# Down projections in Strassen's form: sums of weight blocks made ahead and kept in device memory, outer halves split early

### What does this kernel compute?

```python
D_MODEL, SEQ, D_FF = 1024, 512, 2816
# first block
f = (jax.nn.silu(h @ ffn_w_gate[l]) * (h @ ffn_w_up[l])) @ ffn_w_down[l]
x = x + rmsnorm(f, post_ffn_norm[l])
...
# layers of the second block, twice
def conv_ffn(x, w_up, conv_w, w_down):
    h = causal_dwconv_2(x @ w_up, conv_w)
    g, v = jnp.split(h, 2, axis=-1)
    return (jax.nn.silu(g) * v) @ w_down
...
f = conv_ffn(x, ffn_w_up[layer], ffn_conv_w[layer], ffn_w_down[layer])
x = layer_norm(ALPHA * x + f, ln_g[layer, 1], ln_b[layer, 1])
```

### What was edited?

All four weight sums (T1 to T4) of all 11 steps are made by GpSimd during the up projection: SyncE stages 1 MB of blocks in `extra0`, GpSimd makes four sums in place, one behind the other, and SyncE stores them to `w_sums` in device memory (`stage`, `weight_sums`, `store`), one step in two chunks of the up projection. The down projection loads the first block from the weights and the sums from `w_sums`. VectorE's T3 and GpSimd's T1, T2, T4 leave the down projection, and the two splits of 512 columns become one of 1024. The outer activation halves are split once for each step of 128 features, in place in `aR`, during the first part: ScalarE makes the high part of 768 columns, VectorE the low one; GpSimd's splits of the second part are gone. The order in which blocks lie in the weights and in `aR` changes with it, as does the order of the ring (`extra0` is now its fourth buffer).

```diff
+    w_sums = nc.dram_tensor("w_sums", (3, 11, 128, 2048), F32, kind="Internal").ap()
...
+        R.at = up(R.at)
+        outer_r = at("outer_r", R.at, [128, 11, 1536], F32R)
         aR = R("aR", [128, 11, 1536])
         extra1 = at("extra1", FT, [128, 2048])
-        raw_ring = [raw[1], raw[0], extra0, extra1]
+        raw_ring = [raw[1], raw[0], extra1, extra0]
...
-        B_RAW = (3, 0, 1, 2, 3, 2)
+        B_RAW = (3, 0, 1, 2, 3, 0, 1, 2, 3)
         raw_landed = (landed[1], landed[0], *landed_extra)
-        B_KS = ((1, 2), (3, 4), (5, 6), (7, 8), (9, 10), (0,), *((k,) for k in range(11)))
+        B_KS = ((0, 1), (2, 3), (4, 5), (6, 7), (8, 9), (10,), *((k,) for k in range(11)))
...
+        def outer(k):
+
+            return aR[:, k, 768:1536], outer_r[:, k, 0:768], outer_r[:, k, 768:1536]
...
-                first = {"P1": (2, 0, "w01"), "P5": (0, 1, "w01"), "P7": (3, 2, "w2"), "P6": (1, 3, "w3")}
-
...
                 def ready_b(v):
                     w.wait_ge(*dn.dve.at(n, "wlo", v))
-                    w.wait_ge(*dn.pool.at(n, "alo", v))
+                    w.wait_ge(*dn.dve.at(n, "blo", B_KS[v][-1]))
                 def part_b(v, p, kk, j, start, end):
-                    r, h = v % 4 // 2, 2 * (v % 2)
-                    a, b = (h + kk, h + kk) if p == "P4" else (h + 1, h) if p == "P2" else (h, h + 1)
-                    return product(p, j, r, a, b, start, end)
+                    b, a = {"P4": (kk, 2), "P2": (1, 1), "P3": (0, 0)}[p]
+                    ms, ns = slice(256 * a + 128 * j, 256 * a + 128 * j + 128), slice(512 * b, 512 * b + 512)
+                    _, hi, lo = outer(B_KS[v][kk])
+                    return three(ps[banks[p][j]][:, :], hi[:, ms], lo[:, ms], w_half(wH, v)[:, ns], w_half(wL, v)[:, ns], start, end)
...
                 w.wait_ge(*landed_a(n, q))
-                w.wait_ge(*dn.pool.at(n, "T1", q))
                 e.activation(wH[r][:, 0:1024], src[:, 0:1024], ACT.Copy).then_inc(*dn.act.one(n, "w01", q))
-                w.wait_ge(*dn.dve.at(n, "T3", q))
-                e.activation(wH[r][:, 1024:1536], src[:, 1536:2048], ACT.Copy).then_inc(*dn.act.one(n, "w2", q))
-                w.wait_ge(*dn.pool.at(n, "T2", q))
-                e.activation(wH[r][:, 1536:2048], store(q), ACT.Copy).then_inc(*dn.act.one(n, "w3", q))
+                e.activation(wH[r][:, 1024:2048], src[:, 1024:2048], ACT.Copy).then_inc(*dn.act.one(n, "w23", q))
+
+            def high_outer(n, k):
+                src, hi, _ = outer(k)
+                w.wait_ge(*dn.pool.at(n, "S4", k))
+                e.activation(hi, src, ACT.Copy).then_inc(*dn.act.one(n, "bhi", k))
             def high_b(n, v):
                 w.wait_ge(*half_free(n, v))
-                if v < 6:
-                    w.wait_ge(*dn.pool.at(n, "T4", B_KS[v][-1]))
-                else:
-                    w.wait_ge(*landed_b(n, B_KS[v][0]))
+                w.wait_ge(*landed_b(n, v))
                 e.activation(w_view(wH, v), w_source(v), ACT.Copy).then_inc(*dn.act.one(n, "whi", v))
-                if v >= 6:
-                    w.wait_ge(*dn.pool.at(n, "S4", B_KS[v][0]))
-                e.activation(a_view(agH, v), a_source(v), ACT.Copy).then_inc(*dn.act.one(n, "bhi", v))
             def down(n, turn_tile, finish):
                 for q in range(1, 11):
                     high_a(n, q)
+                    if q > 1:
+                        high_outer(n, q - 2)
                 high_b(n, 0)
+                high_b(n, 1)
                 for j in range(2):
                     w.wait_ge(*dn.pe.at(n, "P1", j))
                     e.activation(part(j, 0), q4v(ps[4 + j][:, :]), ACT.Copy).then_inc(*dn.act.one(n, "P1", j))
-                for v in range(1, 9):
+                high_outer(n, 9)
+                high_b(n, 2)
+                high_b(n, 3)
+                high_outer(n, 10)
+                for v in range(4, 9):
                     high_b(n, v)
                 finish(2)
                 high_b(n, 9)
...
-            def third_sum(n, q):
-
-                src = raw_a(q)
-                w.wait_ge(*landed_a(n, q))
-                e.tensor_tensor(src[:, 1536:2048], src[:, 1536:2048], src[:, 512:1024], ALU.subtract).then_inc(*dn.dve.one(n, "T3", q))
-
             def low_a(n, q):
                 r, src = (q + 1) % 2, raw_a(q)
                 w.wait_ge(*dn.act.at(n, "ahi", q))
                 e.tensor_tensor(agL[r][:, :], aR[:, q, 0:1024], agH[r][:, :].bitcast(F32), ALU.subtract).then_inc(*dn.dve.one(n, "alo", q))
-                for name, cs, part_of in (("w01", slice(0, 1024), src[:, 0:1024]), ("w2", slice(1024, 1536), src[:, 1536:2048]),
-                                          ("w3", slice(1536, 2048), store(q))):
+                for name, cs in (("w01", slice(0, 1024)), ("w23", slice(1024, 2048))):
                     w.wait_ge(*dn.act.at(n, name, q))
-                    e.tensor_tensor(wL[r][:, cs], part_of, wH[r][:, cs].bitcast(F32), ALU.subtract).then_inc(*dn.dve.one(n, name, q))
+                    e.tensor_tensor(wL[r][:, cs], src[:, cs], wH[r][:, cs].bitcast(F32), ALU.subtract).then_inc(*dn.dve.one(n, name, q))
+
+            def low_outer(n, k):
+                src, hi, lo = outer(k)
+                w.wait_ge(*dn.act.at(n, "bhi", k))
+                e.tensor_tensor(lo, src, hi.bitcast(F32), ALU.subtract).then_inc(*dn.dve.one(n, "blo", k))
             def low_b(n, v):
                 w.wait_ge(*dn.act.at(n, "whi", v))
...
-                    if m == 21:
-                        weight_sums(n, 0)
                     k = m % 11
                     w.wait_ge(*ffn.dve.at("a", c0 + m))
                     if m < 11:
-                        e.tensor_tensor(aR[:, k, 768:1024], aR[:, k, 512:768], aR[:, k, 768:1024], ALU.subtract).then_inc(*dn.pool.one(n, "S3", k))
+                        e.tensor_tensor(aR[:, k, 512:768], aR[:, k, 256:512], aR[:, k, 512:768], ALU.subtract).then_inc(*dn.pool.one(n, "S3", k))
                     else:
                         w.wait_ge(*dn.pool.at(n, "S3", k))
-                        e.tensor_tensor(aR[:, k, 256:512], aR[:, k, 1280:1536], aR[:, k, 768:1024], ALU.subtract).then_inc(*dn.pool.one(n, "S2", k))
+                        e.tensor_tensor(aR[:, k, 768:1024], aR[:, k, 1280:1536], aR[:, k, 512:768], ALU.subtract).then_inc(*dn.pool.one(n, "S2", k))
                         w.wait_ge(*dn.pool.at(n, "S2", k))
-                        e.tensor_tensor(aR[:, k, 0:256], aR[:, k, 256:512], aR[:, k, 512:768], ALU.add).then_inc(*dn.pool.one(n, "S1", k))
+                        e.tensor_tensor(aR[:, k, 0:256], aR[:, k, 768:1024], aR[:, k, 256:512], ALU.add).then_inc(*dn.pool.one(n, "S1", k))
+                    if m % 2:
+                        weight_sums(n, m // 2)
             def weight_sums(n, q):
-                src = raw_a(q)
-                w.wait_ge(*dn.dve.at(n, "T3", q))
-                if q:
-                    w.wait_ge(*dn.dve.at(n, "alo", q - 1))
-                e.tensor_tensor(store(q), src[:, 1536:2048], src[:, 0:512], ALU.add).then_inc(*dn.pool.one(n, "T2", q))
-                e.tensor_tensor(src[:, 512:1024], src[:, 512:1024], src[:, 0:512], ALU.subtract).then_inc(*dn.pool.one(n, "T1", q))
-
-            def fourth_sum(n, q):
-
-                w.wait_ge(*dn.dve.at(n, "w3", q))
-                w.wait_ge(*landed_a(n, q))
+                b11, b12, b22, b21 = (extra0[:, 512 * j:512 * j + 512] for j in range(4))
+                w.wait_ge(*D["staged"].at(n, q))
+                e.tensor_tensor(b22, b22, b12, ALU.subtract).then_inc(*dn.pool.one(n, "T3", q))
+                w.wait_ge(*dn.pool.at(n, "T3", q))
+                e.tensor_tensor(b12, b12, b11, ALU.subtract).then_inc(*dn.pool.one(n, "T1", q))
+                w.wait_ge(*dn.pool.at(n, "T1", q))
+                e.tensor_tensor(b11, b22, b11, ALU.add).then_inc(*dn.pool.one(n, "T2", q))
                 w.wait_ge(*dn.pool.at(n, "T2", q))
-                e.tensor_tensor(store(q), raw_a(q)[:, 1024:1536], store(q), ALU.subtract).then_inc(*dn.pool.one(n, "T4", q))
-
-            def low_b(n, v):
-                w.wait_ge(*dn.act.at(n, "bhi", v))
-                e.tensor_tensor(a_view(agL, v), a_source(v), a_view(agH, v).bitcast(F32), ALU.subtract).then_inc(*dn.pool.one(n, "alo", v))
+                e.tensor_tensor(b21, b21, b11, ALU.subtract).then_inc(*dn.pool.one(n, "T4", q))
             def down(n):
-                for q in range(1, 11):
-                    weight_sums(n, q)
-                    fourth_sum(n, q - 1)
-                fourth_sum(n, 10)
-
-                def outer_sum(ks):
-                    w.wait_ge(*dn.dve.at(n, "alo", ks[-1]))
-                    w.wait_ge(*dn.pool.at(n, "S1", ks[-1]))
-                    for k in ks:
-                        e.tensor_tensor(aR[:, k, 256:512], aR[:, k, 1024:1280], aR[:, k, 256:512], ALU.subtract).then_inc(*dn.pool.one(n, "S4", k))
+                for k in range(11):
```

(158 more changed lines are left out.)

### What does the profiler show before the change?

How to read it: one execution, slowest core, us unless ns; L and a number is a source line. 1 busy time by engine, 2 the same in 40 slices (tenths; PEclk the granted TensorE clock), 3 DMA queues, 4 the chain that set the end, 5 groups by cost and what they waited for, 6 DMA issues and landing times.

```text
span 1938.9 us, 23526 instructions
## 1 busy us (share of the span) xinstructions
PE 1816.4 (94%) x9552; PEld 1501.4 (77%) x9552; DVE 1213.7 (63%) x1625; ACT 813.0 (42%) x1331; POOL 730.8 (38%) x430
## 2 busy tenths in 40 slices
PE   7999989999987999999999999878999999998886
PEld 6789978888865778777898888666788888887665
DVE  5685635233369855784366656798663565565988
ACT  6664434222234643667434333344333244333442
POOL 1434522001257944220221123579402411233785
PEclk9999989999999999999999999999999999999999
DMA  5211032323233332110222322342323223223431
GB/s 196 80 62 45 8 144 75 117 95 122 90 141 133 106 126 88 66 44 1 87 72 102 101 95 94 145 152 91 97 93 122 88 87 107 89 97 120 152 109 54
DMA packets 33735, 188.83 MB, mean 97 GB/s; under 512 B 3618, under 2 KB 6730, under 8 KB 15450
## 3 DMA queue, kind: packets, MB, share of 16 engines
q1 hardware_dynamic: 33628, 187.34, 27.4%
HBM read 185.18 MB, written 3.68 MB: 97 GB/s over the span
## 4 chain that ended last, share of the span: by engine, by line
PE 74%; DVE 14%; POOL 9%; ACT 2%; issue 1%; DMA 1%; SPq 0%; POOLq 0%; ACTq 0%
PE ps L679 21%; PE ps L681 21%; PE ps L680 21%; DVE wL L2049 7%; POOL agL L2876 4%; DVE agL L2045 3%; POOL aR L2889 2%; PE ps L1286 2%; POOL x L2895 1%; POOL wL L2929 1%; PE ps L1253 1%; PE ps L1249 1%; PE ps L1271 1%; PE ps L759 1%; PE ps L886 1%
## 5 line engine op out<-in xcount | busy, mean ns | idle before, releaser
L679 PE MATMUL ps<-hH,wH 128*128 128x512 f32 (+1 forms) x1568 | 594.9, 379 | 4.4 <-DVE rows L2554 1.5
L681 PE MATMUL ps<-hH,wL 128*128 128x512 f32 (+1 forms) x1568 | 590.0, 376 | 0.0
L680 PE MATMUL ps<-hL,wH 128*128 128x512 f32 (+1 forms) x1568 | 589.9, 376 | 0.0
L2929 POOL TENSOR_TENSOR wL<-raw,wH 128x1024 fp32r<-128x1024 f32 (+2 forms) x86 | 207.3, 2433 | 451.3 <-ACT wH L1519 443.4
L679 PEld LDWEIGHTS ps<-hH,wH 128*128 128x128 f32 x1568 | 295.1, 188 | 59.4 <-DVE rows L2554 2.0
L681 PEld LDWEIGHTS ps<-hH,wL 128*128 128x128 f32 x1568 | 295.1, 188 | 54.3
L680 PEld LDWEIGHTS ps<-hL,wH 128*128 128x128 f32 x1568 | 295.3, 188 | 52.0
L1519 ACT ACTIVATE wH<-raw 128x1024 fp32r<-128x1024 f32 (+2 forms) x226 | 223.7, 1040 | 143.1 <-PE ps L681 140.0
L679 PE MATMUL ps<-wH,agH 128*128 128x512 f32 x462 | 192.6, 417 | 85.9 <-DVE wL L2049 52.6
L2700 DVE SCALAR_TENSOR_TENSOR ft<-ps,cols,ft 128x511 f32<-128x511 f32 (+1 forms) x176 | 131.8, 749 | 184.1 <-ACT ft L1947 181.0
L2125 DVE TENSOR_TENSOR wL<-raw,wH 128x1024 fp32r<-128x1024 f32 (+1 forms) x140 | 194.2, 1428 | 45.3 <-ACT wH L1519 45.3
(11 more groups left out here) (414 smaller groups left out, 2754.5 us busy)
## 6 DMA issues: line engine op xcount, KB each, us to landing
raw<-in_wbig SPq DMA_DIRECT2D x133, 1024.0 KB, 4.8
extra<-in_wbig SPq DMA_DIRECT2D x24, 1024.0 KB, 4.9
rows<-in_rows SPq DMA_DIRECT2D x12, 512.0 KB, 5.7
x<-in_x SPq DMA_DIRECT2D x8, 512.0 KB, 5.5
out<-x SPq DMA_DIRECT2D x4, 512.0 KB, 4.0
u_rows<-u_scratch SPq DMA_DIRECT2D x4, 384.0 KB
extra<-in_wbig SPq DMA_DIRECT2D x3, 512.0 KB, 3.7
raw<-in_wbig SPq DMA_DIRECT2D x2, 512.0 KB, 3.5
```

The costliest lines, as they stand in the source:

```text
L679: e.matmul(o, hi, m_hi, start=first, stop=False)
L680: e.matmul(o, hi, m_lo, start=False, stop=False)
L681: return e.matmul(o, lo, m_hi, start=False, stop=end)
L2929: e.tensor_tensor(wL[r][:, cs], raw[r][:, cs], wH[r][:, cs].bitcast(F32), ALU.subtract).then_inc(*low_pool.one(c, h))
```

### How long did it take before?

| | us |
|---|---|
| median of the runs | 1942.98 |
| the profiled execution's own time | 1940.74 |
| its span | 1938.9 |
| TensorE busy (9552 matmuls) | 1816.4 |
| VectorE busy | 1213.7 |
| ScalarE busy | 813.0 |
| GpSimd busy | 730.8 |
| one sum of 128x512 on GpSimd in 1080 to 1240 us (L2865 on raw, x2) | 1.27 |
| the same in 1220 to 1400 us (L2864, x10) | 1.96 |
| one 1 MB load of weights, median from issue to landing | 4.8 |

### What happened to the run time?

Change in run time: -3.6%.

The kernel takes 1872.26 us (four runs, 1869.87 to 1876.04) in place of 1942.59; the ratio is 0.9639, interval 0.9619 to 0.9659: 70 us faster. The forecast was 1883, with a range of 1862 to 1906. The profiled execution took 1870.28 us.

What follows compares the result with a forecast made beforehand. TensorE was taken to bound the kernel except in the down projections, paced by VectorE, then GpSimd's splits. 85 us lost, less 18 for a new wait and 7 at seams, gave 60 gained: 1883 us, range 1862 to 1906.

Steps and rivals of the forecast that it cites:

- VectorE's passes of 1024 columns: First part: 2.24 us beside busy GpSimd, 1.1 to 1.4 beside nearly idle; step costs VectorE 4.5 to 5.4, TensorE sets pace.
- the second part becomes TensorE's: Down projection's second part: it loses GpSimd's splits, whose wait was 21.5 us, and TensorE then sets the pace.
- The wait at the start: Start of the down projection: the 6.54 us wait for a load no longer holds up step 1.
- the new wait: Before step 3, whose buffer holds the last sums: ready at 21 to 23 us, wanted after 16 to 17; about 6 us each.
- The term for the sums: Within the delay of step 3: four last GpSimd sums of 1.3 to 1.9 us each.
- The loss before: Down projections before the change: first lasts 133 us against 104 at TensorE's pace; some 29 us lost, 85 in three.
- 18 + 7 = 25: Loss left after the change: 18 us for the wait ahead of step 3, 7 us at the stages' seams.
- the sum of 60 us: Whole kernel: 85 us lost, less 18 for the wait ahead of step 3, less 7 at the seams: 60 us gained.
- The up projection had room: Up projection: takes the added sums and 22 MB of traffic, as TensorE waits for nobody there.
- The feared blocking of SyncE's queue: Up projection: stores delay weights, 3 us in each of 33 chunk pairs, about 1980 us; slower had chance 0.04.

### Why was the prediction right, and where its sum was wrong?

**The main cause.** Each down projection has a first part, 11 steps of 24 matmuls for four of the seven block products, and a second part for the other three. Before, GpSimd's work set the pace of both, not TensorE. The three stages lasted 434.5 us, where 3 x 462 matmuls at TensorE's pace of 0.2267 us (24 in 5.44 us) take 314. The change takes GpSimd's weight sums out of the first part and its splits out of the second, and the stages last 364.7 us: these 69.8 us are the gain. Half of it (36.0 us) lies in the first parts, the other (33.8 us) in the second.

**First part: VectorE was slow because GpSimd worked beside it.** Forecast was that VectorE's passes of 1024 columns would fall from 2.24 to 1.1 to 1.4 us beside a nearly idle GpSimd, that a step would cost VectorE 4.5 to 5.4 us, and that TensorE would set the pace. Measured: passes of 1.2 to 1.5 us, 4.91 us of VectorE in a step, and steps of 5.44 us, TensorE's pace, against 7.37 before. Steps 3 to 10 give 33 of the 36 us. VectorE did not get less to do: its passes cover 3840 columns a step in place of 3584. With GpSimd passes on dead data put into the changed kernel, a step went back to 6.09 us (4.1 us of GpSimd in it) and 6.93 us (5.7 us), against 7.37 us before with 5.55 us, and the kernel to 1883.7 and 1908.9 us. So 1.49 of the 1.93 us of a step are shown to come from GpSimd's time; the other 0.44 us were not isolated.

**Second part: GpSimd's splits set the pace.** Forecast was that the second part becomes TensorE's when they are gone. It fell from 53.9, 62.5 and 65.5 us to 46.6, 51.8 and 49.7. With the low parts alone given back to GpSimd it took 56.1, 59.5 and 58.5 us, and the kernel 1896.9 us: 26 of the 34 us. The other 8 us were not isolated. The time at 1.2 GHz in the second parts fell with the waits, from 24 us to 3.

**The wait at the start: gone, as forecast.** Forecast was that step 1 is no longer held up by a load of 6.54 us. Before, step 0 lasted until step 1 could begin, 10.96, 15.05 and 15.06 us; after, 5.44, 6.39 and 6.39. That is 23 us, in three stages, which the new wait takes back: steps 0 to 2 took 83.1 us before and 80.0 after.

**The new wait: seen, but its price was too small.** Forecast was that step 3's weights come after 21 to 23 us, about 6 us late, as the last sums are made, stored and loaded only after the up projection. They came after 24.8 us (553.2 to 578.0), and TensorE idled 8.2, 9.3 and 9.9 us. The term for the sums was the mis-sized one: four at 1.3 to 1.9 us each were counted, and they took 2.2 us each, since they too stood beside VectorE's passes. The 2.5 us of splits between the load and step 3's first matmul (575.5 to 578.0) are not among its terms. And what follows idle time was left out: 23.8 us of the three first parts ran at 1.2 GHz (20.5 us before the change, so that nothing of this was won back), at which a matmul takes 0.43 us in place of 0.23. With the sums made two chunks earlier nothing ran at 1.2 GHz there, and the kernel took 1840.3 us in place of 1872.3: the wait costs 29 to 32 us. The first parts were 10.6, 11.3 and 12.0 us shorter without it, where 6 each were forecast.

**The loss before was too small too.** "Some 29 us are lost, 85 in three" took the first down projection for all three. The first lasted 136.1 us, the others 147.7 and 150.7: in them step 1 came 4 us later still, and the second part took 62.5 and 65.5 us in place of 53.9. The loss was 434.5 - 314 = 120 us. Left after the change are 364.7 - 314 = 51 us, where the forecast counted 18 + 7 = 25. Both terms were low, by 35 and by 26 us, and that they nearly cancelled was luck: so the sum of 60 us came out near the measured 70. The range held; the sum was better than its terms.

**The up projection had room**, as forecast: TensorE's stretch from the end of one down projection to the start of the next, 537.2 and 407.0 us before, 536.6 and 406.1 after, with 33 stores and 33 loads of 1 MB and all the sums added. The feared blocking of SyncE's queue did not come.

### What carries over to other kernels?

When VectorE paces a stage and GpSimd works beside it on the same on-chip memory, GpSimd's time costs VectorE: in these float32 subtractions of two operands in on-chip memory about half a microsecond for each microsecond. To move GpSimd's work under a stage that TensorE bounds can be worth more than to take passes from VectorE. Work that is made ahead through device memory has to be begun at least one full round of load, sums, store and load before its reader wants it. For the first down projection of the changed kernel the last round (step 10's load, sums and store, then step 3's load into the same buffer) was begun at 548.4 us, 21 us before TensorE wanted it (569.8), and took 30 us (to 578.0); begun at 537.4 us, 34 us ahead, it held up nothing, and the kernel took 1840 us in place of 1872. Read every instance of a repeated stage before one is multiplied by their number.

### What did the runs show of the hardware?

In these two-operand float32 passes VectorE and GpSimd do not slow each other evenly, they take turns by the instruction. In the kernel before (start, length, what; the last line is of the chain):

```profile
604.18 2.31 DVE L2045 TENSOR_TENSOR agL<-aR,agH 128x1024 fp32r<-128x1024 f32 x1
...
603.73 1.68 POOL L2872 TENSOR_TENSOR aR<-extra,aR 128x512 f32<-128x512 f32 x1 [0.63 <-DVE wL L2049]
...
561.18 1.14 DVE agL L2045
```

GpSimd's pass began first and ended at 605.41; VectorE's, issued at 604.18, ended at 606.49, 1.08 us later, about the 1.14 us that such a pass took at 561.18, where GpSimd stood idle. GpSimd is held up likewise: in the changed kernel its pass of 256 columns, which took 0.75 us at 554.14, took 1.65 us in each step behind VectorE's pass. The Trainium skill, page "SBUF — State Buffer", section "SBUF: two separate sides", says that VectorE's instructions with two inputs in SBUF and GpSimd's that read it exclude each other for a whole instruction, and that the loser waits. The traces agree: VectorE's pass ended one pass length (1.08 us) after GpSimd's. By the step times each further microsecond of GpSimd cost VectorE 0.48 us (4.91 to 6.09 us for 2.45 more) and then 0.51 us (6.09 to 6.93 for 1.63 more), not the whole one: part of GpSimd's time is its own waiting, 0.9 of the 1.65 us above.

A store of 1 MB landed after 4.4 us at 565.51, more than 10 us after the load issued before it, and after 8.1 us at 1186.29 of the run with the sums one chunk earlier, right behind loads of 1 MB; so a round of store and load took 13 us in the up projection.
